# SSM carry updates on Pool and two reciprocals on ACT, in a hybrid streaming encoder

**Profiler page.** The page is one execution under the profiler, slowest core; times in us unless marked ns, Lnnn a source line. Parts: engine busy times, 40 slices in busy tenths (PEclk is TensorE's granted clock), DMA queues, the critical chain, the costliest instruction groups (busy, mean ns, idle before and its releaser), DMA issues.

```text
span 18352.1 us, 135581 instructions; the slowest of 8 cores (17983.5 to 18352.1 us)
## 1 busy us (share of the span) xinstructions
PE 9213.3 (50%) x35050; PEld 3885.6 (21%) x35580; DVE 8244.4 (45%) x17610; ACT 3255.9 (18%) x5862; POOL 625.1 (3%) x1180
## 2 busy tenths in 40 slices
PE   0063736364554646273655737374564727365422
PEld 0021312121221212131222313131221303122111
DVE  5545353444444453534434453544444353544423
ACT  2212121111111111211111111111111121111111
POOL 0000000000000000000000000000000000000000
PEclk9976757676766767565666656666666757666655
DMA  1033424243424333242423324232423324132377
GB/s 37 23 65 64 77 57 82 59 74 64 95 53 83 63 74 73 60 76 54 82 57 72 65 60 82 63 60 61 92 58 74 67 57 86 47 76 57 81 144 146
DMA packets 260577, 1294.88 MB, mean 71 GB/s; under 512 B 34458, under 2 KB 77612, under 8 KB 123892
## 3 DMA queue, kind: packets, MB, share of 16 engines
q0 software_dynamic: 163872, 962.67, 29.4%
q1 hardware_dynamic: 95956, 323.51, 5.0%
HBM read 2210.00 MB, written 38.67 MB: 123 GB/s over the span
## 4 chain that ended last, share of the span: by engine, by line
PE 47%; DVE 30%; issue 11%; ACT 7%; DMA 5%; DVEq 1%; ACTq 0%; SPq 0%; another core or an unknown queue 0%; POOLq 0%
PE ps L165 47%; DVE arena_f L165 9%; DVE arena_bf L165 8%; DVE xres L165 5%; ACT arena_bf L165 3%; DVE tiny L165 2%; DVE c L165 2%; DVE stats L165 2%; ACT L165 1%; DMA ring<-wup 1%; DVEq L161 1%; DMA ring<-wdn 1%; ACT xT L165 1%; ACT arena_f L165 1%; DMA arena_bf<-cm 0%
## 5 line engine op out<-in xcount | busy, mean ns | idle before, releaser
L165 PE MATMUL ps<-arena_bf 128*128 128x512 bf16 (+1 forms) x3392 | 1404.1, 579 | 5181.5 <-DVE arena_bf L165 5132.0
L165 PE MATMUL ps<-xT,ring 128*128 128x512 bf16 (+1 forms) x16082 | 3485.6, 382 | 340.2 <-DMA ring<-wup 117.4
L165 PE MATMUL ps<-ring,arena_bf 128*128 128x512 bf16 (+2 forms) x9916 | 2868.4, 455 | 306.0 <-DMA ring<-wdn 120.1
L165 DVE TENSOR_TENSOR arena_bf<-arena_bf 128x512 bf16<-128x512 bf16 (+1 forms) x4608 | 1575.3, 395 | 1901.6 <-ACT arena_bf L165 1871.6
L165 PEld LDWEIGHTS ps<-xT,ring 128*128 128x128 bf16 x16416 | 1574.8, 104 | 2233.4 <-issue 1131.2
L165 DVE TENSOR_TENSOR arena_bf<-ps,arena_f 128x512 bf16<-128x512 f32 (+2 forms) x1052 | 684.3, 651 | 2676.3 <-ACT arena_f L165 2618.5
L165 PE MATMUL ps<-ident_sb,xres 128*128 128x128 f32 (+1 forms) x2112 | 390.4, 370 | 2836.3 <-DVE xres L165 1540.1
L165 PEld LDWEIGHTS ps<-arena_bf 128*128 128x128 bf16 x3456 | 396.7, 132 | 6181.7 <-issue 6181.2
L165 PEld LDWEIGHTS ps<-ring,arena_bf 128*128 128x128 bf16 (+2 forms) x10032 | 1121.4, 112 | 1991.4 <-issue 1384.5
L165 ACT ACTIVATE arena_bf<-ps 128x512 bf16<-128x512 f32 (+2 forms) x1920 | 974.7, 564 | 2984.9 <-PE ps L165 2983.6
L165 DVE TENSOR_TENSOR_SCAN arena_f<-arena_bf,c 128x256 f32<-128x256 bf16 (+1 forms) x2176 | 1461.4, 713 | 55.4 <-DVE c L165 3.0
(11 more groups left out here) (85 smaller groups left out, 4771.5 us busy)
## 6 DMA issues: line engine op xcount, KB each, us to landing
ring<-wup POOLq DMA_DIRECT2D x396, 1024.0 KB, 10.4
ring<-wdn POOLq DMA_DIRECT2D x216, 1024.0 KB, 9.2
arena_bf<-tabs SPq DMA_DIRECT2D x144, 1280.0 KB
ring<-wqkv POOLq DMA_DIRECT2D x90, 1024.0 KB, 10.2
lng<-lng SPq DMA_DIRECT2D x72, 1024.0 KB
ring<-wglu POOLq DMA_DIRECT2D x72, 1024.0 KB, 18.8
ring<-wo POOLq DMA_DIRECT2D x72, 512.0 KB, 23.2
ring<-win POOLq DMA_DIRECT2D x36, 1024.0 KB, 8.7
```

The source lines that it names most:

```text
L165: ins = getattr(eng, nm_)(*a_, **k_)
```

**Starting point.**

| quantity | value |
| --- | --- |
| time, median of 2 runs (range) | 18223.59 us (18199.92 to 18247.26) |
| time of the profiled execution | 18353.69 us |
| its span, slowest core (all cores) | 18352.1 us (17983.5 to 18352.1) |
| busy PE / DVE / ACT / Pool | 50% / 45% / 18% / 3% |
| one SSM core (32 groups), 5370 to 5750 us: PE / DVE / ACT / Pool busy | 85.11 / 228.51 / 78.18 / 10.60 us of 380.00 |
| granted clock of TensorE in that stretch | 0.53 |
| attention, 5012 to 5104 us: PE / DVE / ACT busy | 62.95 / 66.24 / 27.67 us of 92.00 |
| DVE small operations of the carry, 128x1 (tiny and c) | 2048 of 160 ns and 2048 of 220 ns |
| ACT exponential, 64x512, mean | 584 ns |
| DVE multiplication by the reciprocal, 64x512, in attention | 0.68 us |

**Reference program.**

```python
def sink_softmax(s, sink):
    m = jnp.maximum(s.max(-1, keepdims=True), sink)
    e = jnp.exp(s - m)
    return e / (e.sum(-1, keepdims=True) + jnp.exp(sink - m))
...
def s5_block_scan(u, s0, a_bar, b_bar, c):
    bu = jnp.einsum('gpc,blgc->blgp', b_bar, u.astype(jnp.complex64))
    bu = bu.at[:, 0].add(a_bar * s0)
    a = jnp.broadcast_to(a_bar, bu.shape)
    _, s = lax.associative_scan(_lin_combine, (a, bu), axis=1)
    y = jnp.einsum('gcp,blgp->blgc', c, s).real
    return y, s[:, -1]
...
    for i in range(DEPTH):
        # even i: attn_prompt / attn_sample; odd i: ssm_prompt / ssm_sample
        xp = layer_norm(DN_ALPHA * xp + mp, ...)
        xp = layer_norm(DN_ALPHA * xp + swiglu(xp, ffn_w_up[i], ffn_w_down[i]), ...)
```

**Modification.** The four carry operations of each block go from DVE to Pool, with a scratch tile of two buffers and a key for each group in place of one for all groups. In attention the reciprocal of the denominator becomes Ln and Exp(-x) on ACT. In the setup of the SSM tables a reciprocal of an exponential becomes a second exponential with the negated rate. The tags that the change also adds are used only if an environment variable is set.

```diff
+        tinyp = [sb("tinyp%d" % i, [128, 2], F32) for i in range(2)]
...
+            nlr = sm[14]
+            dve(lambda e: e.tensor_scalar(out=nlr[:], in0=lr[:], scalar1=-1.0, scalar2=None, op0=ALU.mult), ["sm4"], ["nlr", "sm14"])
...
-                dve(lambda e: e.reciprocal(out=mn[:], in_=mp[:]), ["cw5"], ["cw4"])
+                act(lambda e: e.activation(out=mn[:], in_=jg[:], func=AF.Exp, scale=nlr[:, q:q + 1]), ["jg", "nlr"], ["cw4"])
...
-                    dve((lambda pd, rd: lambda e: e.reciprocal(out=rd[:, :], in_=pd[0:64, :]))(pd, rd), [pdk], [rdk])
+                    act((lambda pd, rd: lambda e: e.activation(out=rd[:, :], in_=pd[0:64, :], func=AF.Ln))(pd, rd), [pdk], [rdk])
+                    act((lambda rd: lambda e: e.activation(out=rd[:, :], in_=rd[:, :], func=AF.Exp, scale=-1.0))(rd), [rdk], [rdk])
...
-                            dve(lambda e: e.tensor_tensor(out=tiny[:, 2:3], in0=wsc[1][:, ecol:ecol + 1], in1=ai, op=ALU.mult), [("wsc1", par), ("abl", s)], ["tiny"])
-                            dve(lambda e: e.tensor_tensor(out=tiny[:, 3:4], in0=wsc[0][:, ecol:ecol + 1], in1=ai, op=ALU.mult), [("wsc0", par), ("abl", s)], ["tiny"])
-                            dve(lambda e: e.scalar_tensor_tensor(out=c0s[:, q, 0:1], in0=wsc[0][:, ecol:ecol + 1], scalar=ar, in1=tiny[:, 2:3], op0=ALU.mult, op1=ALU.subtract), [("wsc0", par), "tiny", ("abl", s)], [ck_])
-                            dve(lambda e: e.scalar_tensor_tensor(out=c0s[:, q, 1:2], in0=wsc[1][:, ecol:ecol + 1], scalar=ar, in1=tiny[:, 3:4], op0=ALU.mult, op1=ALU.add), [("wsc1", par), "tiny", ("abl", s)], [ck_])
+                            ceng = os.environ.get("KCARRY", "pool")
+                            tp = tinyp[par]
+                            tpk = ("tinyp", par)
+                            cq = ("c0q", s, q)
+                            S.op(ceng, lambda e: e.tensor_tensor(out=tp[:, 0:1], in0=wsc[1][:, ecol:ecol + 1], in1=ai, op=ALU.mult), reads=[("wsc1", par), ("abl", s)], writes=[tpk])
+                            S.op(ceng, lambda e: e.tensor_tensor(out=tp[:, 1:2], in0=wsc[0][:, ecol:ecol + 1], in1=ai, op=ALU.mult), reads=[("wsc0", par), ("abl", s)], writes=[tpk])
+                            S.op(ceng, lambda e: e.tensor_scalar(out=c0s[:, q, 0:1], in0=wsc[0][:, ecol:ecol + 1], scalar1=ar, scalar2=tp[:, 0:1], op0=ALU.mult, op1=ALU.subtract), reads=[("wsc0", par), tpk, ("abl", s)], writes=[cq])
+                            S.op(ceng, lambda e: e.tensor_scalar(out=c0s[:, q, 1:2], in0=wsc[1][:, ecol:ecol + 1], scalar1=ar, scalar2=tp[:, 1:2], op0=ALU.mult, op1=ALU.add), reads=[("wsc1", par), tpk, ("abl", s)], writes=[cq])
```

More of the change, by code:

```diff
@@ L2 @@
 import math
+import os
 import numpy as np
@@ L26 @@
 class Op:
-    __slots__ = ("eng", "emit", "deps", "token", "signal", "is_dma", "ring_wait", "nop")
+    __slots__ = ("eng", "emit", "deps", "token", "signal", "is_dma", "ring_wait", "nop", "tag")
     def __init__(self, eng, emit):
@@ L63, in __init__ @@
         self.bar_lasts = []
+        self.cur_tag = "init"
+        self.annotate = bool(os.environ.get("KANNOT"))
     def barrier(self):
@@ L82, in op @@
         o = Op(eng, rec.calls)
+        o.tag = self.cur_tag
         o.is_dma = dma
@@ L165, in body @@
                             ins = getattr(eng, nm_)(*a_, **k_)
+                            if self.annotate:
+                                ins.annotate(o.tag)
                         if o.is_dma:
@@ L417, in transpose_to_xT @@
         def transpose_to_xT(nb, bl):
+            S.cur_tag = "xT"
             ntok = nb * bl
@@ L432, in layer_norm @@
         def layer_norm(i, sub, nb, bl):
+            S.cur_tag = "ln"
             slot = lng[0]
@@ L451, in ffn @@
             ntok = nb * bl
+            S.cur_tag = "ffn"
             S.barrier()
@@ L493, in rope_tables @@
         def rope_tables(pos0, ntok):
+            S.cur_tag = "rope"
             S.barrier()
@@ L515, in attention @@
             kk, vk = ("KT", l), ("Vc", l)
+            S.cur_tag = "attn"
             S.barrier()
@@ L659, in ssm @@
             ck_ = ("c0", s)
+            S.cur_tag = "ssm"
             S.barrier()
@@ L737, in ssm @@
                         sl = slice(blk * sbl, (blk + 1) * sbl)
-                        dve(lambda e: e.tensor_tensor_scan(out=wsc[0][:, sl], data0=tq[0][:, sl], data1=tq[1][:, sl], initial=c0s[:, q, 0:1], op0=ALU.add, op1=ALU.subtract), [("tq0", par), ("tq1", par), ck_], [("wsc0", par)])
-                        dve(lambda e: e.tensor_tensor_scan(out=wsc[1][:, sl], data0=tq[2][:, sl], data1=tq[3][:, sl], initial=c0s[:, q, 1:2], op0=ALU.add, op1=ALU.add), [("tq2", par), ("tq3", par), ck_], [("wsc1", par)])
+                        dve(lambda e: e.tensor_tensor_scan(out=wsc[0][:, sl], data0=tq[0][:, sl], data1=tq[1][:, sl], initial=c0s[:, q, 0:1], op0=ALU.add, op1=ALU.subtract), [("tq0", par), ("tq1", par), ck_, ("c0q", s, q)], [("wsc0", par)])
+                        dve(lambda e: e.tensor_tensor_scan(out=wsc[1][:, sl], data0=tq[2][:, sl], data1=tq[3][:, sl], initial=c0s[:, q, 1:2], op0=ALU.add, op1=ALU.add), [("tq2", par), ("tq3", par), ck_, ("c0q", s, q)], [("wsc1", par)])
                         ecol = (blk + 1) * sbl - 1
@@ L783, in ssm @@
                     dma_out(nip_d[s], sendT[32:64, :], ["ktr"])
+            S.cur_tag = "glu"
             zkeys = [("zT", k) for k in range(KC)]
```

**After the run.** The edit cost 5.3% of the run time.

The changed kernel took 19243.64 us (median; 19135.54 to 19386.11), the kernel before 18249.27 us beside it: a ratio of 1.0528, 95% interval 1.0481 to 1.0575, or 994 us more. On this chip an execution can have one die at a lower granted clock and some per cent longer, and in the session of the experiments most were so; experiments are therefore compared by cores of like granted clock, or by parts of the trace that hardly depend on it (the 16 SSM stages of the kernel before took 6130 to 6135 us on all eight cores of the profiled execution, whose spans lie 369 us apart).

What follows compares the result with a forecast made beforehand. The prediction took no engine as full in the SSM stage; the order of waits sets the time. Carries -365, column boundaries +630, GLU +240, attention +390 and setup about -75 us sum to +820: 19,040 us, range 18,600 to 19,600.

Steps and rivals of the forecast that it cites:

- The column boundary: SSM column ends: bm and cm loads, queued on Pool behind the carries, leave late, exposing 5.6 us at 112 columns, +630 us.
- The late GLU: After the SSM core: the first wglu pair leaves Pool's queue late, about 15 us in 16 stages, +240 us.
- The carries: SSM groups: second carry off DVE saves 0.71 us for each of 512, -365 us; first stays about 1.2 us.
- Attention: 260 reciprocals move to ACT; if Ln and Exp reload the table at each switch, a step takes 6.9 us, +390 us.
- the case without reloads: Attention with no ACT table reload: a step stays near 5.2 us and the total near 18,600 us; chance 35%.
- Setup: The setup before the stages was to save about 75 us.

**Why the prediction was right, and where its terms were not.**

The prediction said slower, 19,040 us; the change took 19243.64 us. The main cause is the one that it put first: Pool's queue issues the loads of the SSM matrices bm and cm in program order, and the carries now stand ahead of them, so the next column's load leaves only after the last scan of the column before it. Moving those issues ahead, on the same queue and with the carries still on Pool, cut the 16 prompt SSM stages from 7076 to 6112 us (6135 before the change); moving the four wglu loads ahead as well made the kernel 197 us faster than before the change (17819 us against 18016 at the same clock).

- **The column boundary: right mechanism, too small.** 5.6 us at each of 112 boundaries were forecast, 630 us; 8.47 us were lost at each, 949 us. From the last scans to the next column's matmul the forecast had 10.1 us, and a boundary read in the trace took 13.2. The carry on Pool took 2.6 us instead of 1.2, and bm held up cm for 6.7 us from its issue, where the forecast had 4.7. The two loads do run one after the other, as forecast.
- **The late GLU: right, too large.** 15 us in each of 16 stages were forecast (240 us), about 9.5 us were lost (152 us).
- **The carries: the gain was eaten.** The second carry off DVE was to save 0.71 us a group, 365 us in all, and the first was to cost the same on Pool as on DVE. The first did not: from the first scans to the second block's a group took 3.29 us instead of 2.67. A group inside a column took 12.05 us instead of 12.09, so the second carry's gain came (0.66 us of the 0.71), the first took 0.62 of it back, and almost nothing of the 365 us was left. The step that failed is the 1.2 us for four Pool operations and two hand-overs between engines; scans waited 1.9 us for them.
- **Attention: wrong.** A reload of ScalarE's table at each switch between Ln and Exp was to add 390 us. The trace has 316 table loads before and after, and none of them lies inside an attention pass: none was added. Twelve steps of one attention pass took 63.3 us instead of 64.3, and a whole pass, with its first step, 84.7 instead of 87.7. For the case without reloads the forecast had a step at 5.2 us, and by the same 12 steps it is 5.28. The Trainium skill ("ScalarE: Activation LUTs", section "Table sets: the hidden batching unit") lists a set that holds both exp and ln; the trace agrees, with those 316 loads. The forecast gave the case without reloads 35% and should have made it the likeliest.
- **Setup: right.** 75 us were forecast, 95 were saved. With the reciprocals alone put back on DVE the kernel took some 200 us more than the change at like clock. The traces account for about 143 of them, the 95 of the setup and 48 in attention; some 30 of the rest may be the comparison by mean clock, which counts the setup's higher clock with it (an estimate), and what is left stays open.

That the total came within 204 us is luck, though the direction and its cause are not: errors offset each other, 319 us too little at the boundaries and some 350 us of carry gain that did not come, against 390 us of table loads that did not come, 88 us too much for the GLU, and gains of 48 us in attention and 20 in the setup that were not counted.

**What to carry to other kernels.**

Before work goes to an engine that looks idle, read what its queue issues: one that is busy 3% of the time can be the one whose program order keeps transfers a column ahead, and a wait in front of an issue turns prefetch into an exposed load. If the work has to go there, move the issues in program order ahead of the waits; here that alone turned a loss of 5% into a gain of about 1%. Busy time taken off an engine is not time gained: DVE's fell by 1682 us here, and a group of the SSM stage took 12.05 us instead of 12.09. The carry that the next scans wait for cost its whole way to Pool and back, 1.9 us instead of about 1.3 on DVE; only the one whose result the next instructions do not need gave time back.

**What the runs showed of the hardware beyond that.**

- A 128x1 operation on Pool is slower while DVE multiplies. Of the 2048 TENSOR_SCALAR of the carry on one core, 504 took over 0.8 us (the usual one 0.34 to 0.39), and all 504 overlapped a 128x512 bf16 product on DVE; of the 1420 that overlapped none, 99 in 100 took under 0.39. All 504 belong to the second carry of a group, which runs beside the products, and its 396 that overlapped none were as quick as the first carry's. The Trainium skill ("GPSIMD Engine Reference", section "Key points") says that Pool shares its SBUF interfaces with DVE and contends with DVE instructions that have two SBUF inputs. The trace agrees, as these products have two; no run took the products away to show the cause.
- A load of 256 KB lands later beside a larger one. bm took 6.1 us (median) when it was issued at a column's start, 0.5 us after the 1280 KB of the SSM tables, and 3.9 us when it was issued in the middle of a column. That the shared traffic is the reason is likely, and was not tried alone.
